# Differential attention in turns, with the product banks copied out and some steps on other engines

### What does this kernel compute?

```python
N_HEADS_A = 8; HEAD_DIM_A = 64; V_DIM_A = 128; SEQ = 2048; D_MODEL = 1024

def diff_attention(q, k, v, rel_table, q_g, k_g, lam, lam_init, sub_g):
    # q, k: (B,S,H,2,d) ; v: (B,S,H,2d) ; rel_table (N_BUCKETS,H)
    q = rmsnorm(q) * q_g
    k = rmsnorm(k) * k_g
    for i in range(s // Q_BLOCK):                # causal
        logits = jnp.einsum('bqhmd,bkhmd->bhmqk', qb, kb) * HEAD_DIM_A ** -0.5
        logits = logits + bias[None, :, None]    # by distance, constant from 113 positions on
        logits = jnp.where(mask, logits, -jnp.inf)
        p = jax.nn.softmax(logits, axis=-1)      # (B,H,2,Tq,Tk)
        attn = p[:, :, 0] - lam * p[:, :, 1]
        outs.append(jnp.einsum('bhqk,bkhe->bqhe', attn, vb))
    o = jnp.concatenate(outs, axis=1)            # (B,S,H,2d)
    return (rmsnorm(o) * sub_g * (1.0 - lam_init)).reshape(b, s, 1024)

proj = h @ w_in                                  # h (B,S,1024); q, k and v of a head: 128 columns each
```

### What does the change do?

A head takes its blocks in the order 7, 0, 6, 1, 5, 2, 4, 3. All engines walk through turns, one for each step, with 20 before the first and 8 after the last. When a block ends, VectorE copies banks 4 and 5 as a whole to SBUF, and the next block's first product waits for this copy (s_ev) instead of for s_od; the reciprocals, the scaling, the subtraction and the norm work on the copy. What follows a block is spread over the next six turns: reciprocals on VectorE, scaling of the second map on GpSimd, subtraction and squares on VectorE, the gain on GpSimd, the logarithm and exponential on ScalarE, the last scaling on GpSimd, transposes on TensorE, the copy on VectorE. The eight q and k projections of the next head stand at the first turn of each block, their norms and the value projections at turns in between. The copies of the q and k projections out of PSUM move from ScalarE to VectorE, and so do the squares of the sub-norm.

The diff, cut to its core (for the turns of the projections, their code is that of before with the new index u):

```diff
-    return [(h, Qb, jp) for h in range(H) for Qb in range(8) for jp in range(Qb + 1)]
+Q_ORDER = (7, 0, 6, 1, 5, 2, 4, 3)
+UNITS = (("q", 3), ("k", 0), ("k", 1), ("k", 2), ("k", 3), ("q", 0), ("q", 2), ("q", 1))
+UNIT_OF = {u: n for n, u in enumerate(UNITS)}
+MM_TURNS = (0, 8, 9, 16, 18, 24, 27, 32)
+NRM_TURNS = (5, 13, 14, 20, 22, 28, 31, 35)
+V_TURNS = (3, 11, 19, 26)
+PROLOGUE = (("mm", 0), ("mm", 1), ("mm", 2), ("nrm", 0), ("v", 0), ("mm", 3), ("nrm", 1), ("mm", 4), ("nrm", 2),
+            ("v", 1), ("mm", 5), ("nrm", 3), ("mm", 6), ("nrm", 4), ("v", 2), ("mm", 7), ("nrm", 5), ("nrm", 6),
+            ("v", 3), ("nrm", 7))
+
+
 def attention_steps():
+    return [(h, Qb, jp) for h in range(H) for Qb in Q_ORDER for jp in range(Qb + 1)]
+
+
+def attention_turns():
+
+    fill = {t - len(PROLOGUE): [(kind, 0, u)] for t, (kind, u) in enumerate(PROLOGUE)}
+    for h in range(1, H):
+        for kind, turns in (("mm", MM_TURNS), ("nrm", NRM_TURNS), ("v", V_TURNS)):
+            for u, t in enumerate(turns):
+                fill.setdefault(36 * (h - 1) + t, []).append((kind, h, u))
+    return fill
...
+    fill = attention_turns()
+    T0, T1 = -len(PROLOGUE), NS + 8
+    block_of = {}
+    for s, (h, Qb, jp) in enumerate(steps):
+        if jp == Qb:
+            block_of[s] = len(block_of)
+    LAG_T = 5
+    p_order = []
+    for t in range(T0, T1):
+        p_order += fill.get(t, [])
+        if t - LAG_T in block_of:
+            p_order.append(("T", block_of[t - LAG_T]))
     fring = ffn1_ring()
     fbank, fbefore = ring_table(fring, (4, 5, 6, 7))
-    pbank, pbefore = ring_table([k for k in att if k[0] in ("mm", "nrm", "v", "T")], (6, 7))
+    pbank, pbefore = ring_table(p_order, (6, 7))
...
-        tb_ = [room.take(F32, 128) for _ in range(2)]
+        osb = [room.take(F32, 516).rearrange("p (s e) -> p s e", s=2) for _ in range(2)]
+        tb_ = [room.take(F32, 128) for _ in range(4)]
         odb = [room.take(F32, 128) for _ in range(4)]
+        ogb = [room.take(F32, 128) for _ in range(4)]
         onb = [room.take(BF16, 128) for _ in range(4)]
         rcb = [room.take(F32, 8) for _ in range(3)]
         ssb = [room.take(F32, 4) for _ in range(3)]
-        junkb = [room.take(BF16, 128) for _ in range(4)]
+        junkb = [room.take(F32, 128) for _ in range(2)]
...
         def pool_program(pool):
...
+            for t in range(T0, T1):
...
+                if t - 1 in block_of:
+
+                    q = block_of[t - 1]
+                    pool.wait_ge(s_rc, 2 * q + 2)
+                    for sub in range(2):
+                        n = 2 * q + sub
+                        if n >= 4:
+                            pool.wait_ge(s_od, n - 3)
+                        pool.tensor_scalar(tb_[n % 4][:], osb[q % 2][:, sub, 129:257], rcb[q % 3][:, 4 + sub:5 + sub],
+                                           None, ALU.mult).then_inc(s_ta, 1)
+                if t - 2 in block_of:
+                    q = block_of[t - 2]
+                    for sub in range(2):
+                        n = 2 * q + sub
+                        pool.wait_ge(s_od, n + 1)
+                        pool.tensor_tensor(ogb[n % 4][:], odb[n % 4][:], gsb[:], ALU.mult).then_inc(s_og, 1)
+                if t - 4 in block_of:
+                    q = block_of[t - 4]
+                    pool.wait_ge(s_or, q + 1)
+                    pool.wait_ge(s_og, 2 * q + 2)
+                    if q >= 2:
+                        pool.wait_ge(s_tr, q - 1)
+                    for sub in range(2):
+                        n = 2 * q + sub
+                        pool.tensor_scalar(onb[n % 4][:], ogb[n % 4][:], ssb[q % 3][:, 2 + sub:3 + sub], None,
+                                           ALU.mult).then_inc(s_on, 1)
...
+        def pe_projection(pe, key):
...
+                mm.then_inc(s_qkm, 1)
...
+        def pe_scores(pe, s):
...
+            pe.wait_ge(s_qk, 8 * h + 1 + max(UNIT_OF[("q", Qb // 2)], UNIT_OF[("k", jp // 2)]))
...
+        def pe_values(pe, s):
+            h, Qb, jp = steps[s]
+            vh, E = vhs[h % 2], Eb[s % 4]
+            diag = jp == Qb
+            pe.wait_ge(s_E, s + 1)
+            if Qb - jp <= 1:
+                pe.wait_ge(s_fix, fixes[s])
+            pe.wait_ge(s_v, 4 * h + jp // 2 + 1)
+            if jp == 0 and s > 0:
+                pe.wait_ge(s_ev, block_of[s - 1] + 1)
+            for sub in range(2):
+                for jj in range(2):
+                    if diag and jj > sub:
+                        continue
+                    c0 = jj * 256 + sub * 128 - (128 if (diag and jj == 1) else 0)
+                    for m in range(2):
+                        mm = pe.matmul(psum[:, 4 + sub, m * 129:m * 129 + 129], E[:, m, c0:c0 + 128],
+                                       vh[:, 2 * jp + jj, 0:129],
+                                       start=(jp == 0 and jj == 0 and m == 0), stop=(diag and jj == sub),
+                                       skip_group_check=True)
+            mm.then_inc(s_PV, 1)
...
-                        pe.wait_ge(s_v, 4 * h + Qb // 2 + 1)
-                        if 8 * h + Qb > 0:
-                            pe.wait_ge(s_od, 2 * (8 * h + Qb))
...
+            for t in range(T0, T1):
+                for key in fill.get(t, []):
+                    pe_projection(pe, key)
+                if t - LAG_T in block_of:
+                    q = block_of[t - LAG_T]
+                    key = ("T", q)
                     pt = psum[:, pbank[key], 0:128].bitcast(BF16)
                     pe.wait_ge(s_on, 2 * q + 2)
                     pe_pbank_free(pe, key)
                     for sub in range(2):
                         mm = pe.transpose(pt[:, sub * 128:(sub + 1) * 128], onb[(2 * q + sub) % 4][:], idb[:])
                     mm.then_inc(s_tr, 1)
+                if 0 <= t < NS:
+                    pe_values(pe, t)
+                if 0 <= t + 2 < NS:
+                    pe_scores(pe, t + 2)
...
         def act_attention(act):
...
-                    act.activation(qfb[n % 3][:], psum[:, pbank[key], :], AF.Identity).then_inc(s_qf, 1)
...
+                if t - 3 in block_of:
+                    q = block_of[t - 3]
+                    ss = ssb[q % 3]
+                    act.wait_ge(s_oq, 2 * q + 2)
+                    if q >= 3:
+                        act.wait_ge(s_on, 2 * (q - 2))
+                    act.activation(ss[:, 2:4], ss[:, 0:2], AF.Ln, bias=EPS, scale=1.0 / 128).then_inc(s_ol, 1)
+                    act.wait_ge(s_ol, q + 1)
+                    act.activation(ss[:, 2:4], ss[:, 2:4], AF.Exp, scale=-0.5).then_inc(s_or, 1)
+                s = t + 2
+                if 0 <= s < NS:
...
-                        act.activation(junkb[n % 4][:], odb[n % 4][:], AF.Square,
-                                       accum_out=ss[:, sub:sub + 1]).then_inc(s_oq, 1)
...
+        def dve_bias(dve, s):
...
+            for t in range(T0, T1):
+                if 0 <= t + 1 < NS:
+                    dve_bias(dve, t + 1)
+                for kind, h, u in fill.get(t - 1, []):
+                    if kind == "nrm":
+                        n = 8 * h + u
+                        what, T = UNITS[u]
+                        dst, gain = (qTs, gq) if what == "q" else (kTs, gk)
+                        dve.wait_ge(s_plr, n + 1)
+                        if h >= 2:
+                            dve.wait_ge(s_S, 36 * (h - 1))
+                        dve.scalar_tensor_tensor(dst[h % 2][:, T * TB:(T + 1) * TB], qfb[n % 3][:], gain,
+                                                 plrb[n % 2][:], ALU.mult, ALU.mult).then_inc(s_qk, 1)
+                for key in fill.get(t, []):
+                    kind, h, u = key
+                    if kind == "mm":
+                        n = 8 * h + u
+                        dve.wait_ge(s_qkm, n + 1)
+                        if n >= 3:
+                            dve.wait_ge(s_qk, n - 2)
+                        dve.tensor_copy(qfb[n % 3][:], psum[:, pbank[key], :]).then_inc(s_qf, 1)
+                    elif kind == "v":
+                        dve.wait_ge(s_vm, 4 * h + u + 1)
+                        if h >= 2:
+                            dve.wait_ge(s_PV, 36 * (h - 1))
+                        dve.tensor_copy(vhs[h % 2][:, u * 4:(u + 1) * 4, 0:128],
+                                        psum[:, pbank[key], :].rearrange("p (t e) -> p t e", e=128)).then_inc(s_v, 1)
+                if t - 2 in block_of:
+                    q = block_of[t - 2]
+                    for sub in range(2):
+                        n = 2 * q + sub
+                        dve.wait_ge(s_ta, n + 1)
+                        if n >= 4:
+                            dve.wait_ge(s_og, n - 3)
+                        dve.scalar_tensor_tensor(odb[n % 4][:], osb[q % 2][:, sub, 0:128],
+                                                 rcb[q % 3][:, 2 * sub:2 * sub + 1], tb_[n % 4][:],
+                                                 ALU.mult, ALU.add).then_inc(s_od, 1)
```

(119 more changed lines are left out.)

102 lines of the change are left out of this document (11 added, 91 removed).

### What did one profiled run look like?

How to read it: one execution, slowest core, us unless ns; L and a number is a source line. 1 busy time by engine, 2 the same in 40 slices (tenths; PEclk the granted TensorE clock), 3 DMA queues, 4 the chain that set the end, 5 groups by cost and what they waited for, 6 DMA issues and landing times.

```text
span 2381.8 us, 36298 instructions; the slowest of 8 cores (2373.4 to 2381.8 us)
## 1 busy us (share of the span) xinstructions
PE 1969.0 (83%) x12132; PEld 961.7 (40%) x12132; DVE 1124.7 (47%) x2238; ACT 845.0 (35%) x1477; POOL 100.9 (4%) x132
## 2 busy tenths in 40 slices
PE   3679999996576767866776799886599789999999
PEld 1234444442244434544443344342244334444443
DVE  0646666665343443343444213216522556666666
ACT  4401111114565765765766411147511531111110
POOL 0000000000110110110110000000000000000000
PEclk9789999998697987988986799999899989999999
DMA  9442432424400000000000331210112202121104
GB/s 222 66 72 45 76 58 53 81 45 142 94 14 1 15 14 2 15 15 1 19 19 19 97 81 36 55 36 1 36 36 45 54 1 54 27 53 28 34 21 142
DMA packets 21857, 114.42 MB, mean 48 GB/s; under 512 B 2952, under 2 KB 4016, under 8 KB 13360
## 3 DMA queue, kind: packets, MB, share of 16 engines
q0 software_dynamic: 9216, 76.55, 17.6%
q1 hardware_dynamic: 12464, 35.55, 4.5%
HBM read 171.85 MB, written 16.78 MB: 79 GB/s over the span
## 4 chain that ended last, share of the span: by engine, by line
PE 72%; DVE 10%; ACT 7%; issue 6%; DMA 3%; DVEq 1%; SPq 0%; ACTq 0%; POOLq 0%
PE psum L629 12%; PE psum L602 12%; PE psum L608 12%; PE psum L750 6%; PE psum L783 5%; PE psum L789 5%; PE psum L804 5%; PE psum L694 4%; PE psum L728 3%; PE psum L711 3%; PE psum L845 2%; ACT arena L979 2%; DVE arena L1202 2%; DMA arena<-wblob 2%; DVE arena L1197 2%
## 5 line engine op out<-in xcount | busy, mean ns | idle before, releaser
L1109 DVE SCALAR_TENSOR_TENSOR arena<-psum,arena 128x512 f32<-128x512 f32 x704 | 478.3, 743 | 0.4 <-DVE arena L1072 0.2
L932 ACT ACTIVATE arena<-psum 128x512 f32<-128x512 f32 x176 | 104.8, 597 | 798.1 <-PE psum L602 798.1
L602 PE MATMUL psum<-arena 128*128 128x512 bf16 x1408 | 339.3, 385 | 38.6 <-DMA arena<-wblob 14.3
L629 PE MATMUL psum<-arena 128*128 128x512 bf16 x1408 | 338.1, 382 | 18.9 <-DVE arena L1109 17.0
L750 PE MATMUL psum<-arena 128*128 128x129 bf16 x2176 | 194.7, 238 | 192.2 <-DVE arena L1202 162.3
L608 PE MATMUL psum<-arena 128*128 128x512 bf16 x1408 | 337.0, 383 | 0.0
L979 ACT ACTIVATE arena<-psum 128x1024 bf16<-128x1024 f32 (+1 forms) x288 | 273.8, 972 | 88.6 <-PE psum L728 85.3
L1100 DVE TENSOR_TENSOR arena<-arena,psum 128x512 bf16<-128x512 f32 x176 | 120.9, 688 | 361.4 <-PE psum L608 341.1
L750 PEld LDWEIGHTS psum<-arena 128*128 128x128 bf16 x2176 | 151.7, 106 | 254.1 <-issue 246.8
L602 PEld LDWEIGHTS psum<-arena 128*128 128x128 bf16 x1408 | 138.0, 99 | 207.2 <-issue 47.2
L629 PEld LDWEIGHTS psum<-arena 128*128 128x128 bf16 x1408 | 136.7, 98 | 191.6 <-issue 32.3
(11 more groups left out here) (94 smaller groups left out, 1635.3 us busy)
## 6 DMA issues: line engine op xcount, KB each, us to landing
arena<-wblob POOLq DMA_DIRECT2D x34, 1024.0 KB, 9.7
arena<-wblob POOLq DMA_DIRECT2D x22, 1536.0 KB, 13.2
arena<-xT SPq DMA_DIRECT2D x4, 2048.0 KB, 21.0
xspill<-arena SPq DMA_DIRECT2D x4, 2048.0 KB, 7.8
arena<-xspill SPq DMA_DIRECT2D x4, 2048.0 KB, 19.5
outT<-arena SPq DMA_DIRECT2D x32, 256.0 KB, 2.9
arena<-wblob POOLq DMA_DIRECT2D x8, 768.0 KB, 8.0
arena<-ebscr SPq DMA_DIRECT2D x128, 4.0 KB
```

The lines of the kernel that those rows point to most:

```text
L602: mm = pe.matmul(psum[:, j, :], wg[:, kc, j * 128:(j + 1) * 128], hb[T][:, kc, :], start=(kc == 0), stop=(kc == NCH - 1))
L629: mm = pe.matmul(psum[:, bank, :], wd[:, jj, d * 128:(d + 1) * 128], hid[:, jj, :], start=(jj == 0), stop=(jj == 1))
L1109: dve.scalar_tensor_tensor(xb[T][:, d, :], psum[:, bank, :], ffn_hg[f][:, d:d + 1], xb[T][:, d, :], ALU.mult, ALU.add).then_inc(s_res[f], 1)
```

### What were the times without the change?

| | |
|---|---|
| time, median of three runs | 2380.66 us |
| the profiled execution: its own time, and its span on the slowest core | 2383.59 us, 2381.8 us |
| spans of the eight cores | 2373.4 to 2381.8 us |
| TensorE matmul busy | 1969.0 us (83%) |
| VectorE busy | 1124.7 us (47%) |
| ScalarE busy | 845.0 us (35%) |
| GpSimd busy | 100.9 us (4%) |
| exponentials of the 288 steps, first to last start | 662.3 to 1341.8 us |
| chain of waits: TensorE, VectorE, ScalarE, issue | 72%, 10%, 7%, 6% |

### What was predicted before the run?

TensorE's waits, largest at block borders, were taken to bound the attention, with ScalarE's exponentials then pacing turns without projections. 2380.7 - 162.3 (border idle) + 7 (kept) - 31 (clock) gave about 2194 us, range 2135 to 2255.

### Faster or slower?

New time over old: 1.0059, so slower.

The changed kernel takes 2395.98 us, the median of five runs, against 2380.66 us before. The ratio is 1.0059, with a 95% interval of 1.0041 to 1.0076: it is slower, by about 15 us, where 2194 us was forecast. (Runs in which the cores of one die were slowed are left out of every ratio here and of the experiments' medians.) The profiled execution took 2396.91 us, its slowest core's span is 2395.3 us.

The account below looks back on a forecast made before the run.

Parts of the forecast that it names:

- The border wait of 162.3 us goes, and only 7 us come back: At 64 block borders TensorE's 162.3 us idle before products goes; the last head's eight borders keep about 0.9 us each.
- Nothing else on TensorE's order waits for the block's chain: Unstated in the prediction: its sum removes the 162.3 us of TensorE idle and has no term for waits at the transposes.
- The clock rises and gives 31 us: In the attention, less TensorE idle lifts the clock from 0.87 towards 1.00, about 60 us shorter; half, 31 us, is taken.
- ScalarE sets the pace of turns without a projection: In the attention, ScalarE loses projection copies and squares, but its 273.8 us of exponentials stay and limit turns without projections.
- The way to a slower kernel, GpSimd's chain half waited for, 2394 us: Six new GpSimd operations, at most 6.24 us a block; half waited for loses 200 us; any slower kernel had chance 0.04.

### Why was the prediction wrong?

The main cause: the wait that the change takes away at the block borders came back at the transposes of the finished blocks, where TensorE's idle grew from 7.7 to 101.8 us. And TensorE's granted clock fell from 0.88 to 0.82 instead of rising: its busy time grew by 36.1 us, more than the 22.6 us of idle that were saved in all. When the transposes alone were put eight turns after a block instead of five, the changed kernel fell from 2396.0 to 2314.9 us; when on GpSimd the square of the new projection alone was put behind the block's small operations, to 2310.4 us. With both it took 2290.0 us, still 96 us above the forecast, so the late transposes are about half of the miss.

The forecast was 2380.7 - 162.3 + 7 - 31, about 2194 us. By the spans of the two profiled executions the change was to be worth -186.3 us and was worth +13.5. Term by term:

- **The border wait of 162.3 us goes, and only 7 us come back.** The wait did go, but 27.1 us are left behind the bank copy, 20 us more than reckoned, and 18 us more came up behind the bias products (26.5 to 44.9 us). So the idle before products fell by 115.3 us and not by 155. This is 40 us of the miss.
- **Nothing else on TensorE's order waits for the block's chain.** This is the step that failed. It was left unsaid: the sum took the idle as removed and had no term for the transposes, though they stand in TensorE's static order and need the end of the same chain. Before, the border wait itself gave the chain its time. The idle that came up there is 94.1 us of the miss. It doesn't need GpSimd: with the bank copy alone put into the kernel before, the border wait fell to 76.0 us, the idle before transposes went from 7.7 to 83.1 us, and the time was 2390.9 us, slower than the kernel before. In the changed kernel the chain has five turns before the transposes, but GpSimd's order puts other work in front: in one case the last scaling could have begun at 1085.29 us and began at 1089.49, since the square of a projection and the following block's scaling came first. With the six operations that went to GpSimd put on VectorE instead, the time was 2332.4 us and the transposes still waited 84.7 us, 62.0 of them for the last scaling.
- **The clock rises and gives 31 us.** It fell: 0.88 to 0.82 between 700 and 1200 us, and 0.86 to 0.82 over the stage from 662 to 1342 us, where the forecast started from 0.87; and TensorE was busy 36.1 us longer with the same matmuls. With the 31 us that didn't come, that is 67 us of the miss. The reasoning was that less idle means a higher clock, and the idle hardly shrank (412.8 to 390.2 us). Among the kernels with the new block order less idle did go with a higher clock: 390.2 us with 0.82, 356.5 with 0.88 (the six operations on VectorE), 347.6 with 0.90 (transposes three turns later), 344.8 with 0.91 (GpSimd's order) and 336.4 with 0.93 (the last two together). But the amount of idle is not all that counts: the kernel before had 0.88 with 412.8 us, and with the bank copy alone put into it 0.88 with 409.3 us, 83.1 of them before the transposes. That the gaps at the transposes hold the clock down in the changed kernel was shown by filling them with matmuls whose result is thrown away: the clock was 0.93, the rest of TensorE's work took 43 to 47 us less, and the kernel 2367.0 us. Why the old order holds a higher clock with more idle stays open; neither the block order nor the places of the projections were put back alone.
- **ScalarE sets the pace of turns without a projection.** It did not: its idle before the exponentials grew from 88.6 to 250.0 us, 248.0 of them until TensorE had made the scores, while its own work fell by 85 us (845.0 to 760.0).
- **The way to a slower kernel, GpSimd's chain half waited for, 2394 us.** It named the place, and that it nearly met the time is luck, since its sum was another: the six operations take 3.46 us a block (four of 0.63, two of 0.47 us) and not up to 6.24 us, the wait for them at the transposes is 84.4 us in all and not 200, and the gains it was set against were not there. It was given too small a chance (0.04 for any slower kernel): its price was reckoned from the length of the operations and not from where they stand in the engine's order.

40 + 94 + 67 us, less 1.4 us of other waits that fell, are the 199.8 us between the forecast and the two profiled spans. What would be left with the transposes cured shows where the rest sits: in the kernel of 2290.0 us, 94.5 us of idle before products (55.3 behind the bias products), where the sum had left some 37.

The GPSIMD Engine Reference of the Trainium skill calls GpSimd, in its introduction, the wrong choice for ordinary elementwise arithmetic, where VectorE is roughly twice as fast. The trace agrees: the scaling of 128x128 takes 0.63 us on GpSimd and took 0.30 us on VectorE when it was put there. But speed alone did not decide here, since moving one operation in GpSimd's order gained more than moving six to VectorE (86 against 64 us).

### What carries over to other kernels?

When a wait at the head of a chain is taken away, look up every later place in the same engine's order that needs the chain's end, and count the time the old wait gave it; if that deadline doesn't move too, the wait moves there. When work goes to a less busy engine, read what stands ahead of it in that engine's order and what that in turn waits for: a light engine with a late item in front is late. And count a gap on TensorE twice, as idle time and as what the clock loses after it. Between two orders of the work, a sum of idle time alone didn't tell which kernel was faster: here 412.8 us of idle went with 2380.7 us, and 390.2 us with 2396.0.

### What did the runs show of the hardware?

The clock fell after a gap and stayed low while TensorE was working again. Stretches of 2 us of the changed kernel, with TensorE's busy time first after the length and the granted clock third from the end:

```profile
1058.00:1060.00 2.00, 2.00 (x13) 0.77 (x12) 0.26 (x1) 1.67 (x2) 2.00 (x3) 1.00 0.00 0
1060.00:1062.00 2.00, 0.18 (x1) 0.00 (x0) 1.77 (x7) 0.20 (x1) 1.05 (x3) 1.00 0.00 0
1062.00:1064.00 2.00, 1.65 (x14) 1.07 (x15) 1.25 (x4) 0.20 (x1) 0.34 (x1) 0.59 0.00 0
1064.00:1066.00 2.00, 2.00 (x23) 2.00 (x22) 0.00 (x0) 1.02 (x1) 1.86 (x3) 0.56 0.02 4
1066.00:1068.00 2.00, 1.81 (x26) 1.19 (x23) 1.12 (x3) 0.36 (x1) 0.02 (x1) 1.00 0.00 0
```

TensorE does next to nothing from 1060 to 1062 (it waits 2.17 us for the bank copy), is granted mostly the lower level, 1.2 GHz, through the four microseconds of dense work that follow, and is back at 2.4 GHz from 1066. A wait of 3.77 us for transposes that began at 1091.03 has the same behind it, and longer:

```profile
1088.00:1090.00 2.00, 0.00 (x0) 0.00 (x0) 0.54 (x2) 1.24 (x3) 2.00 (x4) 0.91 0.00 0
1090.00:1092.00 2.00, 0.97 (x10) 0.91 (x10) 0.70 (x5) 0.00 (x0) 1.61 (x4) 0.50 0.01 4
1092.00:1094.00 2.00, 2.00 (x19) 1.06 (x17) 0.00 (x0) 1.02 (x2) 0.00 (x0) 0.50 0.00 0
1094.00:1096.00 2.00, 1.59 (x16) 0.92 (x12) 1.78 (x5) 1.12 (x4) 1.31 (x2) 0.50 0.00 0
1096.00:1098.00 2.00, 2.00 (x17) 0.96 (x13) 0.06 (x1) 1.53 (x3) 0.33 (x1) 0.50 0.00 0
```

The Trainium skill's page TensorE: Matmul & The Clock Gate, section What's actually happening, has the low clock as the default that activity releases, and the rows agree: 0.50 to 0.59 behind a gap, 1.00 again after dense work (1066).

Two smaller things. On GpSimd a 128x128 f32 scaling by a per-partition value takes 0.63 us, and a product of two such tiles 0.47 us: the one that reads fewer tiles is the slower. And VectorE's squares of 128x128, which take 0.29 us on the average when GpSimd has no small operations, take 0.46 us in the changed kernel and 0.54 us (core 4) when GpSimd's square of a projection stands behind its small operations; in one pair the first took 0.28 us and the second, which began within 0.04 us of a GpSimd product, 0.57 us. The GPSIMD Engine Reference, section Specifications, has the two engines share their SBUF interfaces, with contention when a VectorE instruction has two inputs in SBUF, as these have. The longer times beside GpSimd's work fit that; no run isolates it.
